# Ten landing places for weights in the key and value stage, and fewer in the tiles of h

## The edit

From slot ("kv", 0, 11) to the end of the key and value stage the slots take turns in ten places: four are new and lie in `vB[:, 1]`, the buffer of the second value block, the other six are those of `raw`. The first load into each new place waits for the outputs, state stores and conv tails of the heads of A, whose buffers lie in the same memory. ScalarE's evacuation of the fourth kv block, which writes `vB[:, 1]`, waits in addition for all 64 gate slots. In the tail ten tiles of h serve as landing places instead of fourteen, so its ring has 20 places instead of 24, and ten of its slots are loaded among the last kv slots instead of fourteen.

```diff
-LATE_LANDINGS = 14
-LANDINGS = RAW_MORE + LATE_LANDINGS
+LATE_LANDINGS = 10
+IN_VALUES = range(RAW_MORE, RAW_MORE + 4)
+IN_H = RAW_MORE + 4
+LANDINGS = IN_H + LATE_LANDINGS
...
-LAND_IN = {"middle": range(RAW), "tail": (*range(RAW_MORE, LANDINGS), *range(RAW), 6, 7, 10, 11)}
+VALUES_FROM = AT["kv", 0, 11]
+LAND_IN = {"middle": range(RAW), "kv": (*IN_VALUES, *((VALUES_FROM + r) % RAW for r in range(RAW))),
+           "tail": (*range(IN_H, LANDINGS), *range(RAW), 6, 7, 10, 11)}
...
-    ring = LAND_IN["middle" if at <= WINDOW_END else "tail"]
-    place = ring[at % len(ring) if at <= WINDOW_END else (at - WINDOW_END - 1) % len(ring)]
+    ring, turn = LAND_IN["middle"], at
+    if at > WINDOW_END:
+        ring, turn = LAND_IN["tail"], at - WINDOW_END - 1
+    elif at >= VALUES_FROM:
+        ring, turn = LAND_IN["kv"], at - VALUES_FROM
+    place = ring[turn % len(ring)]
...
-            if LAND[n] >= RAW_MORE:
-                return late_raw[:, LAND[n] - RAW_MORE, :, 2 * P:4 * P]
+            if LAND[n] >= IN_H:
+                return late_raw[:, LAND[n] - IN_H, :, 2 * P:4 * P]
+            if LAND[n] in IN_VALUES:
+                return vB[:, 1, LAND[n] - RAW_MORE, :]
...
+                if LAND[n] in IN_VALUES and LAND_BEFORE[n] < 0:
+                    sp.wait_ge(s["o_lo"], HEADS)
+                    sp.wait_ge(s["s_out"], 16 * HEADS)
+                    sp.wait_ge(s["tails"], 3 * HEADS)
-                if n > WINDOW_END and LAND[n] >= RAW_MORE:
+                if LAND[n] >= IN_H:
                     if LAND_BEFORE[n] < 0:
-                        sp.wait_ge(s["used"], USED[AT["kv", 3, LAND[n] - RAW_MORE]])
+                        sp.wait_ge(s["used"], USED[AT["kv", 3, LAND[n] - IN_H]])
...
+                    if b == 3:
+                        act.wait_ge(s["gate_sum"], 4 * KT)
```

More of the change, by code:

```diff
@@ L120 @@
 WINDOW_END = LAST_SLOT["kv", 3]
-LAND_IN = {"middle": range(RAW), "tail": (*range(RAW_MORE, LANDINGS), *range(RAW), 6, 7, 10, 11)}
-ADA_ROUNDS = [0] * RAW + [len(range(r, len(ADA), ADA_RING)) for r in range(ADA_RING)] + [0] * LATE_LANDINGS
+VALUES_FROM = AT["kv", 0, 11]
+LAND_IN = {"middle": range(RAW), "kv": (*IN_VALUES, *((VALUES_FROM + r) % RAW for r in range(RAW))),
+           "tail": (*range(IN_H, LANDINGS), *range(RAW), 6, 7, 10, 11)}
+ADA_ROUNDS = [0] * RAW + [len(range(r, len(ADA), ADA_RING)) for r in range(ADA_RING)] + [0] * (LANDINGS - RAW_MORE)
 LAND, LAND_VALUE, LAND_BEFORE = [], [], []
 for at in range(len(SLOTS)):
-    ring = LAND_IN["middle" if at <= WINDOW_END else "tail"]
-    place = ring[at % len(ring) if at <= WINDOW_END else (at - WINDOW_END - 1) % len(ring)]
+    ring, turn = LAND_IN["middle"], at
[4 more added lines that the diff above has]
+    place = ring[turn % len(ring)]
     LAND_BEFORE.append(max([n for n in range(at) if LAND[n] == place], default=-1))
@@ L498, in for_split @@
         def for_split(ap, n):
-            if LAND[n] < RAW_MORE:
+            if LAND[n] < IN_H:
                 return by_block(ap)
@@ L548, in load @@
                     sp.wait_ge(s["gate_sum"], GATED[LAND_BEFORE[n]])
-                if n > WINDOW_END and LAND[n] >= RAW_MORE:
+                if LAND[n] in IN_VALUES and LAND_BEFORE[n] < 0:
[3 more added lines that the diff above has]
+                if LAND[n] >= IN_H:
                     if LAND_BEFORE[n] < 0:
-                        sp.wait_ge(s["used"], USED[AT["kv", 3, LAND[n] - RAW_MORE]])
+                        sp.wait_ge(s["used"], USED[AT["kv", 3, LAND[n] - IN_H]])
                     sp.dma_start(landing(n), source(slot).rearrange("p (h n) -> p h n", h=2)).then_inc(arrival(n)[0], 16)
                     return
-                if n > WINDOW_END and LAND[n] >= RAW:
+                if n > WINDOW_END and RAW <= LAND[n] < RAW_MORE:
                     sp.wait_ge(s["o_lo"], HEADS)
```

## The program it belongs to

```python
mod = silu(c) @ ada_w + ada_b;  shift, scale, gate = split(mod)
h = rms_norm(x, norm_w) * (1 + scale) + shift
z = h @ w_in          # q,k,v,gate,beta,decay of A; q,k,v,gate of B; two merge gates
o_a = gdn_branch(...)         # conv + SiLU, delta rule in blocks of 64 frames, norm, * silu(gate)
q, k = rms_norm(q_b), rms_norm(k_b); v = v_b
o_b = band_attention(q, k, v, rel_bias) * silu(gate_b)
merged = sigmoid(m_a) * (o_a @ w_proj_a) + sigmoid(m_b) * (o_b @ w_proj_b)
y = x + gate * (merged @ w_out)
# outputs: y, the last 3 conv rows, the delta state, the new keys and values
```

## Baseline

| | |
|---|---|
| median of 3 runs | 1064.86 us (1062.57 to 1108.49) |
| profiled execution | 1059.2 us, span 1057.3 us (core 3) |
| spans of cores 0 to 3 / 4 to 7 | 1048.0 to 1057.3 / 1031.9 to 1044.8 us |
| PE, DVE, ACT, POOL busy | 88%, 54%, 42%, 54% |
| mean DMA rate | 190 GB/s |
| loads into `raw` from w_in | x384, 256.0 KB, median 3.5 us to landing |

### Its profile

The page is one execution under the profiler, slowest core; times in us unless marked ns, Lnnn a source line. Parts: engine busy times, 40 slices in busy tenths (PEclk is TensorE's granted clock), DMA queues, the critical chain, the costliest instruction groups (busy, mean ns, idle before and its releaser), DMA issues.

```text
span 1057.3 us, 17193 instructions; the slowest of 8 cores (1031.9 to 1057.3 us)
## 1 busy us (share of the span) xinstructions
PE 933.5 (88%) x6456; PEld 684.6 (65%) x6456; DVE 568.2 (54%) x978; ACT 448.2 (42%) x971; POOL 571.8 (54%) x522
## 2 busy tenths in 40 slices
PE   2577686899999999999999998999869988789897
PEld 0122144777777787878787876787647866568665
DVE  1013464355645545555646366557753558355998
ACT  1232134445455554545445555333323322336574
POOL 2002155575668675766757588457723349334464
PEclk9989888899999999999999999999898998899999
DMA  9899963454555465554646557677777675889894
GB/s 245 245 314 314 301 203 101 109 155 125 155 144 160 128 165 137 141 156 129 172 125 173 143 170 213 191 212 214 185 174 214 196 221 166 213 212 279 263 285 156
DMA packets 146565, 200.98 MB, mean 190 GB/s; under 512 B 11293, under 2 KB 81686, under 8 KB 145844
## 3 DMA queue, kind: packets, MB, share of 16 engines
q1 hardware_dynamic: 137984, 184.59, 61.4%
q10 hardware_dynamic: 8052, 14.66, 4.8%
q0 software_dynamic: 448, 0.65, 0.5%
HBM read 197.20 MB, written 2.66 MB: 189 GB/s over the span
## 4 chain that ended last, share of the span: by engine, by line
PE 57%; DMA 16%; DVE 12%; POOL 8%; issue 4%; ACT 3%; SPq 1%; ACTq 0%; POOLq 0%; DVEq 0%
PE ps L1878 22%; PE ps L1902 16%; DMA wide_raw<-in_ada_w 9%; DMA raw<-in_w_in 6%; POOL wlo L589 4%; PE ps L1625 3%; PE ps L1871 3%; DVE H L589 3%; PE ps L1567 2%; PE ps L1897 2%; DVE wlo L589 2%; ACT whi L582 2%; PE ps L1696 1%; PE ps L1683 1%; DVE xT L1358 1%
## 5 line engine op out<-in xcount | busy, mean ns | idle before, releaser
L589 POOL TENSOR_TENSOR wlo<-raw,whi 128x512 fp32r<-128x512 f32 x211 | 289.9, 1383 | 228.7 <-ACT whi L582 228.3
L1878 PE MATMUL ps<-whi,H 128*128 128x512 f32 x892 | 329.1, 419 | 22.6 <-DVE wlo L589 11.0
L582 ACT ACTIVATE whi<-raw 128x512 fp32r<-128x512 f32 x320 | 197.0, 633 | 218.8 <-DMA raw<-in_w_in 105.8
L1878 PEld LDWEIGHTS ps<-whi,H 128*128 128x128 f32 x892 | 172.4, 193 | 70.9 <-DVE wlo L589 15.8
L1878 PE MATMUL ps<-wlo,H 128*128 128x512 f32 x446 | 178.3, 400 | 0.0
L589 DVE TENSOR_TENSOR wlo<-raw,whi 128x512 fp32r<-128x512 f32 x109 | 97.0, 893 | 97.4 <-ACT whi L582 97.0
L1902 PE MATMUL ps<-H,whi 128*128 128x512 f32 x352 | 120.4, 424 | 1.3 <-POOL wlo L589 1.3
L589 POOL TENSOR_TENSOR Ol<-raw,Oh 128x512 fp32r<-128x512 f32 x69 | 94.5, 1378 | 43.7 <-ACT Oh L582 43.6
L1871 PE MATMUL ps<-wide_raw,cz 128*32 128x512 f32 x256 | 71.4, 725 | 43.5 <-DMA wide_raw<-in_ada_w 41.9
L1878 PEld LDWEIGHTS ps<-wlo,H 128*128 128x128 f32 x446 | 86.7, 194 | 15.7 <-issue 2.6
L1532 POOL TENSOR_TENSOR H<-xT,H 128x512 fp32r<-128x512 f32 x12 | 17.8, 1485 | 115.5 <-ACT H L883 115.5
(11 more groups left out here) (301 smaller groups left out, 1650.3 us busy)
## 6 DMA issues: line engine op xcount, KB each, us to landing
raw<-in_w_in SPq DMA_DIRECT2D x384, 256.0 KB, 3.5
wide_raw<-in_ada_w SPq DMA_DIRECT2D x64, 512.0 KB, 9.8
raw<-in_ada_w SPq DMA_DIRECT2D x64, 256.0 KB, 4.3
late_raw<-in_w_out SPq DMA_DIRECT2D x42, 256.0 KB, 7.2
raw<-in_w_proj_a SPq DMA_DIRECT2D x18, 256.0 KB, 5.6
sig<-in_x ACTq DMA_DIRECT2D x4, 1024.0 KB, 12.4
late_raw<-in_w_proj_a SPq DMA_DIRECT2D x14, 256.0 KB, 5.1
late_raw<-in_w_proj_b SPq DMA_DIRECT2D x14, 256.0 KB, 8.1
```

Of the source, the lines that this page charges most:

```text
L582: act.activation(for_split(part(n, 0), n), for_split(landing(n), n), ACT.Copy).then_inc(s["hi"], 1)
L589: eng.tensor_tensor(for_split(part(n, 1), n), for_split(landing(n), n), for_split(part(n, 0), n).bitcast(F32), ALU.subtract).then_inc(s[se ...
L1878: ins = mm(out, x, part(n, low), start=first and m == 0, stop=final and m == 2)
```

## A guess before measuring

The prediction took the key and value stage as bound by six landing places, with loads started too late: 1064.9 us less 18 us gained there plus 3 us for fewer tiles of h gives 1050 us, range 1034 to 1063 us.

## Measured

The edit saved 1.4% of the run time.

The changed kernel took 1047.76 us (median of 4 runs, 1042.49 to 1114.45) against 1063.71 us of the kernel before (median of 4 runs, 1058.05 to 1108.49). The ratio is 0.9856, 95% interval 0.9808 to 0.9904: 1.4% less, some 15 us.

What follows compares the result with a forecast made beforehand.

Steps and rivals of the forecast that it cites:

- The load is started too late, not moved too slowly: Key and value stage: six landing places bind it; ten let a load start about four slots earlier.
- 61.9 us as the queue's wait for the gate sums: Stage, queue that issues the loads: it waits 61.9 us for VectorE's gate sums to free a landing place.
- about half of 35.5 us: Key and value stage: of the 35.5 us that could go, 18 us were taken as the gain.
- The ceiling: Stretches at 780, 860 and 900 us: 395 matmuls at 187 per 40 us take 84.5 us, so 35.5 us could go.
- the attention's own chain: Key and value stage: part of TensorE's lack, which more places don't shorten; a reason for taking only 18 us.
- Four tiles of h fewer cost 3 us: Tail: four fewer tiles hold weights of the projections ahead; 3.9 us at most, 3 us taken.
- the price of a megabyte not loaded ahead: Tail: 1.05 MB not loaded ahead cost at most 3.9 us at 268 GB/s.
- The way to the other side: First value-buffer landing waits for the last head, the queue stalls, the tail starts late: 1070 us; no separate chance given.

## Review

### Why the prediction was right, and where it was not

**The main cause.** The key and value stage had too few landing places for the time that a weight takes to land. With ten places instead of six the stretch from the end of its first kv block to the end of its fourth ("the stage" below) took 199.1 us instead of 215.2 us (mean of eight cores), and ScalarE's wait for landings of w_in fell from 85.1 to 41.0 us on core 3. With every other edit of the change kept but six places, the stage took 212.9 us and the kernel 1.0012 (0.9977 to 1.0047) of the kernel before; with eight places the stage took 204.5 us. That it is the number of places is shown by these runs.

**The forecast in sum.** Forecast: 1050 us in a range of 1034 to 1063 us, as 18 us gained in the stage and 3 us lost in the tail. Measured: 1047.76 us against 1063.71 us, the ratio 0.9856 (0.9808 to 0.9904). That the sum came so close is partly luck. The gain in the stage was 16.1 us at the mean of the cores, not 18, and the tail (from the end of the fourth kv block to the end) cost nothing where 3 us were put down; these two errors offset each other. Ahead of the stage the kernel after took 6.1 us more, 3.3 us of it in the modulation, which the change doesn't touch, so at the mean of the cores the profiled execution was only 10.6 us shorter. The slowest core, by which the kernel is measured, gained more than the mean in the stage.

**"The load is started too late, not moved too slowly": right.** On core 3 the second kv block started 262 matmuls in 72.0 us instead of 260 in 82.0 us; the DMA share rose from 0.77 to 0.83 and the rate from 198 to 227 GB/s. Loads didn't land sooner: the median for w_in went from 4.3 us to 4.7 and 5.0 us. One stall in the trace before shows how it works: the six places held two weights and four gate slots; VectorE, idle for 7.58 us, couldn't come to the gates before the weight ahead of them in its order had landed, 8.5 us after its issue; so the queue issued nothing for ten microseconds, and TensorE started 12 matmuls in 11 us (782 to 793 us). With ten places it started 50 in the 11 us that lie as far behind the end of the first kv block. The rival that the places were held by VectorE's own work was tried by cutting the gate sums to an eighth of their columns, 0.28 us instead of 0.75 us each. That saved 4.2 us with six places (211.0 us), while ten places still saved 15.2 us on top (195.8 us). Not tried was to give the gate slots places of their own, so how much of the 16.1 us comes from gates that hold places behind a weight that hasn't landed, and how much from too few loads in flight as such, stays open. One reading of the prediction was short: it took 61.9 us as the queue's wait for the gate sums, but that is the wait for one of their two buffers. With the other it is 116.9 us, and 117.6 us after the change.

The landing of 8.5 us came beside a load of 1 MB in ScalarE's queue that had 50.6% of the DMA engines' time in 772 to 780 us, against 42.5% for the queue of the weights. The Trainium skill says, on the page "DMA: Bandwidth & Descriptors", section "Queues, rings and completion order", that each DMA engine takes turns between the queues for which it has work, packet by packet. The trace agrees in so far as both queues moved data in these 8 us, with these two shares; the order of their packets isn't shown here.

**The size of the gain, "about half of 35.5 us": right in sum (16.1 us), less so in its parts.** The ceiling was counted over three stretches. Those at 780 and 900 us rose, from 136 to 179 matmuls and from 129 to 154. The one at 860 us stayed, 130 and 126. Counted from the end of the third kv block (870.5 us before, 868.0 us after), the next 40 us start 117 and 125 matmuls, and the rest of the fourth block takes 38.3 and 31.0 us: most of that block's gain comes late in it. Behind the first and the third kv block the attention normalizes its keys. The 10 us that begin about 19 us behind the end of the first block, before and after (core 3):

```profile
744.00:754.00 10.00, 6.92 (x22) 5.42 (x22) 9.07 (x12) 1.26 (x2) 8.41 (x8) 0.66 0.76 171
```

```profile
754.00:764.00 10.00, 7.35 (x27) 5.59 (x26) 9.85 (x13) 1.89 (x3) 8.41 (x7) 0.83 0.70 169
```

There VectorE is busy for 9.07 and 9.85 of 10 us and GpSimd for 8.41 in both kernels, and TensorE starts only 22 and 27 matmuls. The prediction had said that part of the lack is the attention's own chain; it had not said which part. That this chain holds those stretches is read from the rows and was not tried. Part of the gain is clock: the granted clock of 780 to 820 us was 0.87, between the levels of 1.2 and 2.4 GHz, while TensorE was busy for 31.35 of 40 us, and 1.00 when it was busy for 38.08.

**"Four tiles of h fewer cost 3 us": wrong.** The step that failed is the price of a megabyte not loaded ahead, 1.05 MB at 268 GB/s. The tail took 108.2 us before and 107.7 us after. With four tiles fewer again (six) it took 109.6 us. So the last four of fourteen places loaded ahead were worth nothing that can be seen, and the next four 1.9 us, half of the price by bytes. A rate of 268 GB/s at a DMA share of 0.89 doesn't make the bytes the bound: VectorE was busy for 32.60 of those 40 us and TensorE for 36.87.

**The way to the other side, a stall of the queue at the first landing in the value buffer: not seen.** The first such load was issued at 708.03 us without a wait, 9 us after the last head's store. The stretch from the last matmul of the heads' k and v units to the end of the first kv block was 119.2 us instead of 116.9 us. With the ring of ten started at the second block it was 118.5 us, and the kernel had 0.9838 (0.9789 to 0.9887) of the time before, against 0.9856 (0.9808 to 0.9904). Whether these 2.3 us are a cost of the change or the spread of executions stays open.

**Left out of the forecast.** The metric is the slowest core, and the gain there was larger than at the mean: core 3, the slowest in both profiled executions, gained 20.3 us in the stage, the mean 16.1 us, and the spread of the stage over the cores fell from 15.2 to 8.0 us. Other runs bear this out: with four new places and two of the old it was 14.0 us, with the ring of ten started at the second kv block 5.1 us.

### What to carry to other kernels

Count a ring of landing places in slots of the engine that starves: six places of which four hold something else are two. When the engine that waits for data waits long, the DMA engines have room and the issuing queue waits for free places, try more places, and look for them in buffers that are written only at the end of the stage. Price a prefetch that you take away by what its absence delays, not by its bytes: of fourteen loads ahead the last four were worth nothing that could be seen here, and the four ahead of them 1.9 us.

### What the runs showed of the hardware

The instruction that issues a load of 256 KB mostly holds SyncE's queue for 0.33 to 0.43 us. With ten places it held it for up to 3.25 us on core 3 (among 21 gate loads into `vB`), and in 714.63 to 719.47 us two took 4.84 us together:

```profile
L572 SPq DMA_DIRECT2D vB<-in_ada_w x21: 327/430/3252, 710.2 to 918.1; - x21
```

```profile
714.63 4.84 SPq L572 DMA_DIRECT2D raw<-in_w_in  x2
```

Before, the longest on core 3 in 655 to 955 us was 2.6 us, but on two other cores an issue was held for 3.0 us with six places too, so it is not the longest that changed. What rose is the number of long ones: between the end of the first kv block and the end of the fourth, over all eight cores, 31 issues were held for more than 1 us with six places (35 where four of the six were the new ones), 52 with eight and 53 with ten. The time to landing rose as well: on core 3 the median of w_in loads was 4.3 us before, and 4.7 us into `raw` and 5.0 us into `vB` after. With more in flight each load took longer here, and the rate rose all the same.
